# Division of the first norm moved behind the projections, in two-pass evictions

### What is the reference?

```python
def rmsnorm(x, g):
    y = xf * lax.rsqrt(jnp.mean(xf * xf, axis=-1, keepdims=True) + EPS)
    return (y * g).astype(x.dtype)

xn = rmsnorm(x, p['norm_mix_g'])                       # D_MODEL = 1024
proj = (xn @ p['w_in'] + p['b_in'])                    # one combined projection
gq, gk, gv, gg, ga, mu, mi, mf, mo, rx, ry, gates = jnp.split(proj, ...)
...                                                    # GLA, mLSTM and RG-LRU branches, gated
x = x + mix @ p['w_out']
xn2 = rmsnorm(x, p['norm_ffn_g'])
x = x + (gelu(u_a) * u_b) @ p['w_down']                # u: conv of xn2 @ w_up
y = rmsnorm(x, norm_f_g)
```

### What does the change do?

x is no longer divided ahead of the projections. ScalarE rounds x times the gain (xnh), VectorE takes the remainder of the same product (xnl), and the projections are fed with these. The factor 1 / root (rv, zero where a token isn't valid) is applied to each product when it is evicted: where tokens are on the free axis by a pass that multiplies the PSUM bank in place and a second one that adds the bias, where they are on the partitions by a factor of one column (rcol), in the pass that was there. The sums of squares are matmuls placed in and behind the first product; par and the first weight unit are requested ahead of x; the step a2 stands behind k1 and not k0, and k1 has banks of its own. ScalarE squares all of x, GpSimd no longer takes remainders of x, VectorE takes those of the first three weight units, and 24 warming matmuls stand ahead in place of 8 and 20.

```diff
+    if u < 3:
+        return "dve"
...
-    "k0": [("a2", 0)], "v0": [("qturn", 0), ("glog", 0), ("gexp", 0)], "v2": [("gkt", 0), ("mrows", 0)], "v4": [("mrowt", 0)],
+    "small0": [("ms", 0)], "k1": [("rcol", 0), ("a2", 0)], "v0": [("qturn", 0), ("glog", 0), ("gexp", 0)], "v2": [("gkt", 0), ("mrows", 0)], "v4": [("mrowt", 0)],
...
-            for q in range(4):
-                sp_.dma_start(xr[:, 2 * q:2 * q + 2, :], io["x"][:, 2 * q:2 * q + 2, :]).then_inc(s(f"x_in{q}"), 16)
             sp_.dma_start(par[:], io["par"]).then_inc(s("par_in"), 16)
             for u in range(UNITS):
                 if u == 1:
+                    for q in range(4):
+                        sp_.dma_start(xr[:, 2 * q:2 * q + 2, :], io["x"][:, 2 * q:2 * q + 2, :]).then_inc(s(f"x_in{q}"), 16)
...
-            keep_warm(8)
-            for k in range(KD // 2):
+            keep_warm(24)
+            def pair_sum(k):
                 pe.wait_ge(s("pairs"), k + 1)
                 for r in range(2):
-                    ins = mm(bank(r)[:, 0:HT], warm[:], xsq[:, 2 * k + 1, r * HT:(r + 1) * HT], start=k == 0, stop=k == KD // 2 - 1)
-            ins.then_inc(s("ms_mm"), 1)
-            keep_warm(20)
+                    ins = mm(bank(4 + r)[:, 0:HT], warm[:], xsq[:, 2 * k + 1, r * HT:(r + 1) * HT], start=k == 0,
+                             stop=k == KD // 2 - 1)
+                return ins
+            def ms(_):
+                pair_sum(KD // 2 - 2)
+                pair_sum(KD // 2 - 1).then_inc(s("first_mm"), 1)
+            def rcols(_):
+                pe.wait_ge(s("rstd"), 1)
+                for g, (a, m) in enumerate(GROUPS + [(PRE, OWN)]):
+                    ins = mm(bank(4)[0:m, g:g + 1], rv[0:1, a:a + m], warm[0:1, 0:1], start=True, stop=True)
+                ins.then_inc(s("first_mm"), 1)
             def job(n, what, i):
-                if n >= 2:
+                if n >= 2 and n != K_TWO:
...
-                            pe.wait_ge(s("xnl_" + left_engine(k)), LEFT_COUNT[k])
+                            pe.wait_ge(s("xnl"), k + 1)
                         wh, wl = weights(b + k)
                         for q, (w, x) in enumerate(((wh, xnh), (wh, xnl), (wl, xnh))):
                             for r, dst in enumerate((big, other)):
                                 ins = wmm(dst[:, 0:HT], w, x[:, k, r * HT:(r + 1) * HT],
                                           start=k == 0 and q == 0, stop=k == KD - 1 and q == 2)
+                        if n == 0 and k in (4, 6):
+                            pair_sum(k // 2 - 2)
...
             def a2(_):
-                pe.wait_ge(s("small_ev"), 1)
+                pe.wait_ge(s("small_ev"), 2)
                 pe.wait_ge(s("consts_in"), 48)
+                pe.wait_ge(s("rstd"), 2)
+                pe.wait_ge(*job_done(1))
...
-            for k in range(0, KD, 2):
-                act.wait_ge(s(f"x_in{k // 2}"), 16)
-                func(xsq[:, k, :], xr[:, k, :], ACT.Square).then_inc(s("sq"), 1)
-            act.wait_ge(s("ms_mm"), 1)
+            first = rounded_at(-1)
+            split(first[0:1])
+            act.wait_ge(s("par_in"), 16)
+            for k in range(KD):
+                if k % 2 == 0:
+                    act.wait_ge(s(f"x_in{k // 2}"), 16)
+                func(xnh[:, k, :], xr[:, k, :], ACT.Copy, scale=par_("g1", k)).then_inc(s("xnh"), 1)
+                if k % 2:
+                    func(xsq[:, k - 1, :], xr[:, k - 1, :], ACT.Square)
+                    func(xsq[:, k, :], xr[:, k, :], ACT.Square).then_inc(s("sq"), 1)
+            split(first[1:3])
+            act.wait_ge(s("first_mm"), 1)
             for r in range(2):
-                func(rstd[:, r * HT:(r + 1) * HT], bank(r)[:, 0:HT], ACT.Sqrt, bias=tiny[:], scale=1.0 / D_MODEL)\
+                func(std[:, r * HT:(r + 1) * HT], bank(4 + r)[:, 0:HT], ACT.Sqrt, bias=tiny[:], scale=1.0 / D_MODEL)\
                     .then_inc(s("std"), 1)
-            first = rounded_at(-1)
-            split(first[0:2])
-            for k in range(KD):
-                act.wait_ge(s("xn"), k + 1)
-                func(xnh[:, k, :], xr[:, k, :], ACT.Copy).then_inc(s("xnh"), 1)
-            split(first[2:])
+            split(first[3:])
...
+                    act.wait_ge(s("small_ev"), 1)
+                    func(ga[:], ga[:], ACT.Identity, bias=par[0:RANK, PAR["bsmall"]:PAR["bsmall"] + 1]).then_inc(s("small_ev"), 1)
+                elif what in TURNED + ("q",):
                     act.wait_ge(s("job"), n + 1)
-                    for dst, r, m in ((ga, R_GA, RANK), (ri, R_MI, H), (rf, R_MF, H)):
-                        b = par[r:r + m, PAR["bsmall"]:PAR["bsmall"] + 1]
-                        func(dst[:, 0:HT], big[r:r + m, 0:HT], ACT.Identity, bias=b)
-                        ins = func(dst[:, HT:T], other[r:r + m, 0:HT], ACT.Identity, bias=b)
-                    then(ins)
-                    act.nop().then_inc(s("small_ev"), 1)
-                    act.nop().then_inc(job_done(n)[0], 1)
-                elif what in TURNED + ("q",):
-                    act.wait_ge(s("job"), n + 1)
-                    slot, m = {"q": (1, 2 * P), "gg": (0, N4), "ry": (1, N4), "mo": (0, N4)}[what]
+                    if what == "q":
+                        act.wait_ge(s("rstd"), 2)
+                    slot, m = {"q": (0, 2 * P), "gg": (0, N4), "ry": (1, N4), "mo": (0, N4)}[what]
+                    if what == "gg":
+                        act.wait_ge(s("qturn_mm"), 1)
                     if what == "ry":
-                        act.wait_ge(s("qturn_mm"), 1)
+                        act.wait_ge(s("rx_ev"), 4)
                     if what == "mo":
                         act.wait_ge(s("turn_mm"), 1)
-                    then(func(tq[:, slot, 0:m], big[0:OWN, 0:m], ACT.Copy))
+                    then(func(tq[:, slot, 0:m], big[0:OWN, 0:m], ACT.Copy, scale=rcol[0:OWN, NG:NG + 1]))
...
-            for k in range(1, KD, 2):
-                dve.wait_ge(s(f"x_in{k // 2}"), 16)
-                then(v.tensor_tensor(xsq[:, k, :], xr[:, k, :], xr[:, k, :], ALU.mult))
+            def xn_left(k):
+                dve.wait_ge(s("xnh"), k + 1)
+                v.scalar_tensor_tensor(out=xnl[:, k, :], in0=xr[:, k, :], scalar=par_("g1", k), in1=xnh[:, k, :].bitcast(F32),
+                                       op0=ALU.mult, op1=ALU.subtract).then_inc(s("xnl"), 1)
+            def pair(k):
                 dve.wait_ge(s("sq"), k // 2 + 1)
                 v.tensor_tensor(xsq[:, k, :], xsq[:, k - 1, :], xsq[:, k, :], ALU.add).then_inc(s("pairs"), 1)
-            dve.wait_ge(s("par_in"), 16)
+            first = rounded_at(-1)
+            split_lo(v, dve.wait_ge, first[0:1], "dve")
+            for k in range(KD):
+                xn_left(k)
+                if k in (3, 5, 7):
+                    pair(k - 2)
+            pair(KD - 1)
+            split_lo(v, dve.wait_ge, first[1:3], "dve")
+            dve.wait_ge(s("consts_in"), 48)
             for r in range(2):
+                half, raw_rv = slice(r * HT, (r + 1) * HT), bank(4 + r)[:, 0:HT]
                 dve.wait_ge(s("std"), r + 1)
-                ins = v.reciprocal(rstd[:, r * HT:(r + 1) * HT], rstd[:, r * HT:(r + 1) * HT])
+                then(v.reciprocal(raw_rv, std[:, half]))
+                ins = v.tensor_tensor(rv[:, half], raw_rv, valid[:, half], ALU.mult)
             then(ins)
-            for k in range(KD):
-                v.scalar_tensor_tensor(out=xr[:, k, :], in0=xr[:, k, :], scalar=par_("g1", k), in1=rstd[:],
-                                       op0=ALU.mult, op1=ALU.mult).then_inc(s("xn"), 1)
-                if k:
-                    left(v, dve.wait_ge, k - 1, "dve")
-            left(v, dve.wait_ge, KD - 1, "dve")
-            def masked(out, src, b, cols):
-                return v.scalar_tensor_tensor(out=out, in0=src, scalar=b, in1=valid[:, cols], op0=ALU.add, op1=ALU.mult)
+            dve.nop().then_inc(s("rstd"), 1)
+            def scaled(out, src, cols, at=0, rows=P):
+                return v.tensor_tensor(out, src, rv[at:at + rows, cols], ALU.mult)
+            def biased(out, src, b, cols):
+                return v.scalar_tensor_tensor(out=out, in0=valid[:, cols], scalar=b, in1=src, op0=ALU.mult, op1=ALU.add)
             def job(n, what, i):
                 big, other = job_banks(n)
-                if what in TURNED + ("small", "q"):
+                if what in TURNED + ("q",):
                     return
                 dve.wait_ge(s("job"), n + 1)
-                if what == "k":
-                    dve.wait_ge(s("consts_in"), 48)
-                    masked(kf[:, i, 0:HT], big[:, 0:HT], par_("bk", i), slice(0, HT))
-                    masked(kf[:, i, HT:T], other[:, 0:HT], par_("bk", i), slice(HT, T)).then_inc(job_done(n)[0], 1)
+                if what == "small":
+                    for dst, r, m in ((ga, R_GA, RANK), (rf, R_MF, H), (ri, R_MI, H)):
```

(134 more changed lines are left out.)

3 lines of the change are left out of this document (2 added, 1 removed).

### What did one profiled run look like?

One profiled execution on the slowest core, in us unless ns is written; L12 is line 12 of the kernel. 1 busy time (PEld: TensorE's weight loads), 2 busy tenths in 40 slices (PEclk: granted clock), 3 DMA queues, 4 the chain that ended last, 5 costly groups with the idle time before them and its releaser, 6 DMA issues.

```text
span 410.4 us, 5061 instructions; the slowest of 8 cores (405.7 to 410.4 us)
## 1 busy us (share of the span) xinstructions
PE 355.4 (87%) x1796; PEld 241.3 (59%) x1796; DVE 270.1 (66%) x449; ACT 225.1 (55%) x356; POOL 174.5 (43%) x102
## 2 busy tenths in 40 slices
PE   5959999939999999998999959687998888868891
PEld 4748987529999997764464315343554444435450
DVE  2693237992347833478948998966457667689881
ACT  2437186130434433635878656365686676776761
POOL 0468540062224221331440077559796476554200
PEclk9989899978999999989999999898999999999997
DMA  7993140031132212495777899999999989987700
GB/s 196 285 304 117 53 154 1 31 124 53 51 104 60 96 53 79 165 291 174 249 262 246 242 326 331 260 359 338 301 312 327 329 256 298 273 298 218 267 0 27
DMA packets 22832, 81.14 MB, mean 198 GB/s; under 512 B 2888, under 2 KB 3160, under 8 KB 22738
## 3 DMA queue, kind: packets, MB, share of 16 engines
q1 hardware_dynamic: 21344, 76.32, 58.4%
q0 software_dynamic: 880, 3.69, 3.3%
q10 hardware_dynamic: 584, 0.82, 0.5%
HBM read 79.63 MB, written 1.19 MB: 197 GB/s over the span
## 4 chain that ended last, share of the span: by engine, by line
PE 47%; DVE 23%; ACT 15%; issue 7%; DMA 5%; POOL 0%; DVEq 0%; SPq 0%; ACTq 0%
PE ps L515 36%; ACT whi L866 7%; DVE wlo L441 5%; DMA raw<-w 3%; ACT ps L1093 3%; DVE xr L1202 2%; DMA xr<-x 2%; PE ps L542 1%; PE ps L715 1%; DVE rg_i L1462 1%; PE ps L529 1%; ACT tq L1115 1%; PE ps L645 1%; PE ps L699 1%; PE ps L701 1%
## 5 line engine op out<-in xcount | busy, mean ns | idle before, releaser
L441 POOL TENSOR_TENSOR wlo<-raw,whi 128x1024 fp32r<-128x1024 f32 x62 | 156.4, 2537 | 179.6 <-ACT whi L866 179.6
L866 ACT ACTIVATE whi<-raw 128x1024 fp32r<-128x1024 f32 x112 | 114.3, 1052 | 51.7 <-PE ps L515 31.4
L441 DVE TENSOR_TENSOR wlo<-raw,whi 128x1024 fp32r<-128x1024 f32 x50 | 90.5, 1830 | 21.3 <-ACT whi L866 19.0
L515 PE MATMUL ps<-xnh,whi 128*128 128x258 f32 x176 | 38.7, 303 | 12.2 <-DVEq L1227 6.3
L515 PEld LDWEIGHTS ps<-xnh,whi 128*128 128x128 f32 x176 | 29.0, 201 | 14.0 <-DVEq L1227 6.6
L515 PE MATMUL ps<-xnl,whi 128*128 128x258 f32 x176 | 37.0, 293 | 0.0
L515 PE MATMUL ps<-xnh,wlo 128*128 128x258 f32 x176 | 36.9, 292 | 0.0
L515 PE MATMUL ps<-whi,xnh 128*70 128x512 f32 (+3 forms) x88 | 34.6, 393 | 0.6 <-DVE wlo L441 0.5
L515 PE MATMUL ps<-wlo,xnh 128*70 128x512 f32 (+3 forms) x88 | 34.2, 388 | 0.0
L515 PE MATMUL ps<-whi,xnl 128*70 128x512 f32 (+3 forms) x88 | 33.9, 386 | 0.0
L515 PE MATMUL ps<-whi,xn2h 128*70 128x512 f32 x66 | 30.3, 460 | 0.9 <-DVE xn2l L1579 0.9
(11 more groups left out here) (349 smaller groups left out, 625.9 us busy)
## 6 DMA issues: line engine op xcount, KB each, us to landing
raw<-w SPq DMA_DIRECT2D x139, 512.0 KB, 6.2
xr<-x SPq DMA_DIRECT2D x4, 516.0 KB, 8.7
gates<-bgate POOLq DMA_DIRECT2D x1, 840.0 KB, 10.6
wm<-wm POOLq DMA_DIRECT2D x1, 768.0 KB, 13.7
o_C<-cno ACTq DMA_DIRECT2D x1, 516.0 KB
bd<-bd POOLq DMA_DIRECT2D x1, 512.0 KB, 16.1
con<-con SPq DMA_DIRECT2D x1, 455.5 KB, 11.7
xo<-xo POOLq DMA_DIRECT2D x1, 280.0 KB, 9.1
```

The lines of the kernel that those rows point to most:

```text
L441: eng.tensor_tensor(wlo[SLOT[u]], raw[SLOT[u]], whi[:, PLACE[u] % HS].bitcast(F32), ALU.subtract)\
L515: ins = mm(*args, **flags)
L866: func(whi[:, j % HS], raw[SLOT[u]], ACT.Copy).then_inc(s("hi"), 1)
```

### How fast was the old version?

| what | value |
| --- | --- |
| time, median of 3 runs | 415.77 us (414.26 to 417.15) |
| the profiled execution | 412.51 us, span of its slowest core 410.4 us |
| spans of the 8 cores | 405.7 to 410.4 us |
| PE busy | 355.4 us (87% of the span) |
| DVE busy | 270.1 us (66%) |
| ACT busy | 225.1 us (55%) |
| POOL busy | 174.5 us (43%) |
| DMA | 81.14 MB, 198 GB/s on average |

### What did the forecast say?

The prediction took the kernel to be bound, where the change acts, by a serial head of sums, root, reciprocal and scaling ahead of the first product. 415.8 - 11 (head) + 1.5 (evictions) gave about 406 us, range 400 to 414.

### Did it help?

New time over old: 0.9885, so faster.

The changed kernel takes 409.38 us (median of 4 runs, 408.85 to 412.34), against 415.44 us before (4 runs, 414.26 to 417.15). The ratio is 0.9885, with a 95% interval of 0.9846 to 0.9925, so it is 1.15% faster, some 4.8 us; the two medians by themselves lie 6.1 us apart (0.9854), which the interval holds. The profiled execution took 408.95 us, and the span of its slowest core was 407.1 us (before: 412.51 and 410.4).

A forecast was written before the change was run, and what follows sets the result against it.

The forecast's parts named there:

- The lead is passed on: Behind the head: everything is chained to TensorE's progress or to weights requested when a slot is freed, so the lead should be kept.
- The two-pass evictions are mostly hidden: VectorE, ten products: the scaling pass adds 0.9 to 1.1 us each, mostly hidden in idle time; 1 to 2 us charged.
- The strongest way to the other side: VectorE sets the pace from q to last rx: evictions cost 10 us, first-product extras 4; about 419 us, no separate chance.
- The lead of the head: From the start to q: without the wait for the norm, q starts near 39.5 us, some 11 us earlier.
- The first part of this step: Head up to the k products: first product and sums end near 23 us, TensorE is free at 35.
- the reciprocals hidden behind the k products: VectorE in the head: the reciprocals run beside the k products and are off the path.
- The base: Start of q in the kernel before, from which the lead was counted: about 50.9 us (43.26 + 7.60).

### Why was the prediction right, and where its sum was off?

**What makes the kernel faster.** The first product no longer waits for the norm. The first matmul of the projections starts at 10.6 us instead of 24.5 (medians of eight cores), so the product of small runs while x is still arriving, with the sums of squares between its parts. The sums take TensorE 0.87 us a pair, the first two pairs between the parts of the product. With the division behind the projections all the same, but with all the sums put ahead of the first product, it started at 21.5 us, and the ratio was 0.9985 (0.9949 to 1.0022) where the changed kernel has 0.9885 (0.9846 to 0.9925). That kernel, too, has the 24 warming matmuls, the new order of requests and the remainders moved off GpSimd, so these make no gain without the early start. It evicted q 3.6 us earlier than the kernel before, the changed kernel 7.2 us earlier. So it takes both parts: the division taken out of the way, with all else that the change contains, gives half of the lead at q, which only pays for what the change costs behind q, and TensorE's work on the product while the sums are still being collected gives the other half, which is the gain.

**The lead is passed on: right.** The prediction said that all that follows is chained to TensorE or to requests for weights, so that the lead is kept. With 5.1 us of warming matmuls put between q and v0, the kernel took 4.0 us longer (ratio 0.9981 against 0.9885), and its last pass moved by 4.4 us in the trace. And where the sums put ahead had cost 3.6 us at the eviction of q, the kernel took 4.1 us longer. The DMA engines are mostly at 9 tenths in the second half, and yet they take nothing up.

**The two-pass evictions are mostly hidden: right.** The prediction charged 1 to 2 us for the ten products of k, mu and rx, whose eviction now takes a pass more (0.77 us for two halves, forecast 0.9 to 1.1). The kernel before with the extra pass alone had a ratio of 0.9992 (0.9958 to 1.0025). The passes take VectorE's idle time, 1.42 us ahead of such an eviction in the kernel before. In one place they show: between two steps of the mLSTM, the first matmul of mown (behind rx1) and that of mtok (behind rx2), it takes 10.0 us instead of 9.2, in the changed kernel and with the passes alone. The strongest way to the other side, where VectorE sets the pace and all ten are paid, did not occur. Here is one eviction of mu in the changed kernel, from the timeline of VectorE:

```profile
117.94 0.77 DVE L1236 TENSOR_TENSOR ps<-ps,rv 128x258 f32<-128x258 f32 x2 [0.66 <-PE ps L512]
118.74 1.00 DVE L1240 SCALAR_TENSOR_TENSOR mrow<-valid,par,ps 128x258 f32<-128x258 f32 x3
```

It is 0.77 + 1.00 us; before it was 0.88 + 0.21 us.

**The lead of the head: the step that was mis-sized.** The prediction had q start 11 us earlier (39.5 us against 50.9), and 406 us at the end; it ended at 409.4 us, within the stated 400 to 414. The first part of this step was better than forecast: the first product and the sums ended at 21.7 us (forecast 23), and TensorE was free at 33.1 (forecast 35). Then 4.5 us were forecast for VectorE's eviction of k1, the column factors and the small product a2. They took 7.6 us on the profiled core (33.1 to 40.7), and q took 4.44 us, where it takes 3.0 at full clock. There were three errors:

- VectorE's chain behind the norm is on the path. The prediction had called the reciprocals hidden behind the k products. But in VectorE's queue, one behind the other, stand two reciprocals (1.77 us each), three evictions of small (0.75 us each), a remainder of weights that waits for ScalarE, and the evictions of k0 and k1. It ended at 36.5, and TensorE was idle for 2.5 us ahead of a2 (1.8 to 2.5 on the eight cores). With the order of a2 and q exchanged nothing was gained (0.9883), as q then waits for the eviction of k0, out of the same chain. With the reciprocals replaced by copies the ratio was 0.9825 (0.9776 to 0.9874), which points to more gain but is not clear of the changed kernel's; the eviction of k1 behind its own product stays.
- The clock. TensorE was busy for 1.37 of 3.8 us ahead of a2, then the granted clock fell to half (the level of 1.2 GHz), on all eight cores. With 11 warming matmuls in the wait it stayed at 1.00 on all eight, and the stretch from a2 to the eviction of q shrank from 8.5 to 5.0 us, of which 1.0 us went back for a later start of a2. The Trainium skill, "TensorE: Matmul & The Clock Gate", Part 1, says of this gate that "the default state is throttled, and activity releases the throttle"; by that rule a wait can cost more than its own length, and the trace agrees with 3.5 us behind a wait of 2.5.
- The base. The start of q before was read from the profiled core, 50.9 us, where the clock was at half for a part of k1 (7.60 us for what takes 5.79 at full clock). The median over the eight cores is 49.2. Against the 40.4 of the changed kernel that is a lead of 8.8 us, and 7.2 when q is evicted, as q is then slower by 1.7 us. From the 11.4 us of the forecast, the base takes 1.7, the later start of q 0.9 and its slower product 1.7.

So the sum is: 13.9 us of earlier start, 7.2 left at the eviction of q, 5.3 at mtok, 4.3 at the last pass, and 4.8 by the timed runs. Of the 2.9 us that are lost behind q, 0.8 us is shown to be the evictions': between mown and mtok TensorE waits 0.5 us for VectorE's eviction in the changed kernel and with the passes alone (0.0 before). The changed kernel's line:

```profile
PE ps L512 <- DVEq L1285: 0.5, 1, 0.5
```

Another 0.8 us, between the last v eviction and mown, is no wait, as TensorE has no idle time there in either kernel (medians 0.0 us); its granted clock is a little lower, 0.950 against 0.960 on average. On the profiled cores the half clock behind a wait for VectorE of 6 to 7 us, which both kernels have ahead of the first mu product, lasts until 88.1 us in the changed kernel (from 83.2) and until 94.3 in the kernel before (from 91.6). What makes it longer no run isolates. The loss was the same at half the lead: with the sums ahead of the first product the lead was 3.6 us at q and 1.7 at mtok, the same 1.9 us less as here (7.2 to 5.3). For the remaining 1.3 us, 1.0 of them between mtok and the last pass, the cause stays open, and the timed runs show less of a loss there. The prediction had charged 1.5 us for the evictions and nothing else behind q.

### What carries over to other kernels?

A factor that belongs to a row of the input can be taken behind the product, and then the product starts as soon as the data is there; but here the gain came only where TensorE really worked in that time, so the sums belong between the parts of the product and not ahead of it. Follow the engine that now applies the factor up to the first product that depends on it, adding everything that stands in its queue, and charge a wait of TensorE of some microseconds for the slower clock behind it too. Read the base of a difference as a median over the cores: on one core a stretch of half clock can lie in the very interval.

### What did the runs show of the hardware?

- The granted clock fell to half behind a hole of TensorE (1.37 us busy of 3.8) on eight cores of eight, and on none when the hole was filled with warming matmuls. The loss was 3.5 us, more than the hole itself. It also fell on all eight (0.55 to 0.83) where the reciprocals were replaced by copies, and (0.66 to 0.86 from 38 to 50 us) where all the sums stood ahead of the first product; in both, a2 started 2.3 us behind the end of k1 (medians), with some 1.2 us of tiny matmuls for the column factors in between.
- One and the same remainder pass of VectorE (128x1024, two inputs in SBUF) took 1.22 to 1.23 us on five cores and 2.73 to 3.09 us on the three where a pass of GpSimd over x (1.17 us) started within it, all in the kernel with the reciprocals replaced by copies. The Trainium skill, "SBUF — State Buffer", section "Who interferes with whom", says that a VectorE instruction with two SBUF inputs contends with a GpSimd instruction that reads SBUF. The trace agrees in kind: the pass is up to 1.86 us longer. No run here isolates it.
- An in-place pass of VectorE over a 128x258 piece of PSUM took 0.43 us, no more than the eviction pass into SBUF (0.88 us for two).
